# One weight split moved to the step ahead, and query pieces regrouped, in a DeltaNet and attention layer on eight cores

### What is the reference?

```python
n = -jnp.einsum('bhncd,bhnsd->bhncs', kb, k) * dec_strict
t = unit_lower_inverse(n)            # five squarings p @ p, t + t @ p
u = jnp.einsum('bhncs,bhnsd->bhncd', t, v * beta[..., None])
...
def step(state, xs):
    u_n, w_n, qk_n, qd_n, kd_n, gt_n = xs
    v_new = u_n - jnp.einsum('bhcd,bhde->bhce', w_n, state)
    o_n = jnp.einsum('bhcd,bhde->bhce', qd_n, state) + jnp.einsum('bhcs,bhse->bhce', qk_n, v_new)
    state = gt_n[..., None, None] * state + jnp.einsum('bhcd,bhce->bhde', kd_n, v_new)
    return state, o_n
...
a_qkv, a_z, a_decay, a_beta, b_q, b_k, b_v, gate_a, gate_b = jnp.split(x @ w_in, splits, axis=-1)
```

### Which lines change?

In `CUTS` the fifth round (`r == 4`) has one query piece in its first place and three in its second, where it had three and one. The unit `V_UNITS + 1` is rounded and subtracted at the end of step 6, right behind `V_UNITS`, and no longer in step 7; there the two calls that did it are left out for the last step, ahead of the split of `V_UNITS + 2`, which stays. In steps 0 to 6 `split_round(act, unit(h, 1))` and `split_rest(dve, unit(h, 1))` are as they were.

```diff
-        CUTS = (0, 4, 6, 12, 18, 24, 25, 26, 27, 28, 29, 30, 31, 32, 35, 36, 37, 38, PIECES)
+        CUTS = (0, 4, 6, 12, 18, 24, 25, 26, 27, 28, 29, 30, 31, 32, 33, 36, 37, 38, PIECES)
...
             copy_proj(act, h, K, 0)
-            split_round(act, unit(h, 1))
             if h == HEADS:
                 round_unit(k, act, V_UNITS + 2)
+            else:
+                split_round(act, unit(h, 1))
...
                 elif r == 4:
                     split_round(act, unit(h + 1, 0))
+                    if h == HEADS - 1:
+                        round_unit(k, act, V_UNITS + 1)
...
-            split_rest(dve, unit(h, 1))
             if h == HEADS:
                 rest_unit(k, dve, V_UNITS + 2)
+            else:
+                split_rest(dve, unit(h, 1))
...
             split_rest(dve, unit(h + 1, 0))
+            if h == HEADS - 1:
+                rest_unit(k, dve, V_UNITS + 1)
```

### Where does the old version spend its time?

How to read it: one execution, slowest core, us unless ns; L and a number is a source line. 1 busy time by engine, 2 the same in 40 slices (tenths; PEclk the granted TensorE clock), 3 DMA queues, 4 the chain that set the end, 5 groups by cost and what they waited for, 6 DMA issues and landing times.

```text
span 935.4 us, 16159 instructions; the slowest of 8 cores (923.7 to 935.4 us)
## 1 busy us (share of the span) xinstructions
PE 871.4 (93%) x5072; PEld 737.6 (79%) x5072; DVE 624.9 (67%) x976; ACT 507.8 (54%) x910; POOL 62.4 (7%) x68
## 2 busy tenths in 40 slices
PE   5999999999999999999779999999899899979996
PEld 4887888888888888888668788987677698758884
DVE  5466564766748667575654656776796775678887
ACT  5255355554555445455443327546777756656774
POOL 0020020200202002020020000001220000000000
PEclk9999799999999999999979999999999999979998
DMA  8500000101001000011020235555867999289993
GB/s 252 168 25 23 24 23 23 47 14 34 24 23 47 23 23 24 23 46 47 23 68 24 87 95 163 184 172 163 294 219 233 320 334 309 91 275 304 339 319 134
DMA packets 34113, 118.47 MB, mean 127 GB/s; under 512 B 4208, under 2 KB 5616, under 8 KB 34032
## 3 DMA queue, kind: packets, MB, share of 16 engines
q1 hardware_dynamic: 33024, 113.78, 37.4%
q0 software_dynamic: 1008, 3.67, 1.4%
HBM read 116.91 MB, written 0.52 MB: 126 GB/s over the span
## 4 chain that ended last, share of the span: by engine, by line
PE 80%; ACT 5%; issue 5%; DMA 5%; DVE 4%; POOL 0%; ACTq 0%; DVEq 0%; SPq 0%; POOLq 0%
PE PP L229 7%; PE PP L231 7%; PE PP L230 7%; PE PP L250 5%; PE PP L252 5%; PE PP L251 5%; PE DA L857 3%; DMA raw<-in_weights 3%; PE DB L857 2%; PE ai_p L230 2%; PE DC L870 2%; PE ai_p L231 2%; PE ai_p L229 2%; PE DA L543 2%; PE DA L800 2%
## 5 line engine op out<-in xcount | busy, mean ns | idle before, releaser
L224 DVE TENSOR_TENSOR wlo<-raw,whi 128x1024 fp32r<-128x1024 f32 x115 | 142.6, 1260 | 62.6 <-ACT whi L219 60.3
L219 ACT ACTIVATE whi<-raw 128x1024 fp32r<-128x1024 f32 x115 | 118.8, 1054 | 17.8 <-DMA raw<-in_weights 12.7
L229 PE MATMUL PP<-xh,whi 128*128 128x512 f32 (+2 forms) x320 | 126.9, 397 | 1.4 <-ACTq L1205 1.4
L231 PE MATMUL PP<-xh,wlo 128*128 128x512 f32 (+2 forms) x320 | 116.8, 365 | 0.0
L230 PE MATMUL PP<-xl,whi 128*128 128x512 f32 (+2 forms) x320 | 116.3, 363 | 0.0
L250 PE MATMUL PP<-whi,xh 128*128 128x512 f32 x166 | 69.9, 421 | 11.8 <-DVE wlo L224 9.6
L231 PEld LDWEIGHTS PP<-xh,wlo 128*128 128x128 f32 x320 | 61.0, 191 | 9.9
L229 PEld LDWEIGHTS PP<-xh,whi 128*128 128x128 f32 x320 | 61.4, 192 | 8.1 <-issue 1.5
L252 PE MATMUL PP<-whi,xl 128*128 128x512 f32 x166 | 66.7, 402 | 0.0
L251 PE MATMUL PP<-wlo,xh 128*128 128x512 f32 x166 | 66.6, 402 | 0.0
L230 PEld LDWEIGHTS PP<-xl,whi 128*128 128x128 f32 x320 | 61.5, 192 | 6.1
(11 more groups left out here) (414 smaller groups left out, 2078.7 us busy)
## 6 DMA issues: line engine op xcount, KB each, us to landing
raw<-in_weights SPq DMA_DIRECT2D x153, 512.0 KB, 4.9
pr<-in_weights SPq DMA_DIRECT2D x20, 512.0 KB, 9.1
oa<-in_weights SPq DMA_DIRECT2D x10, 512.0 KB, 8.3
qT<-in_weights SPq DMA_DIRECT2D x10, 512.0 KB, 8.7
ga<-in_weights SPq DMA_DIRECT2D x10, 512.0 KB, 7.0
xn<-in_x_frame SPq DMA_DIRECT2D x8, 512.0 KB, 11.5
turned_p<-in_ln_g POOLq DMA_DIRECT2D x3, 512.0 KB, 5.4
turned_p<-in_ln_b POOLq DMA_DIRECT2D x3, 512.0 KB, 7.4
```

What stands on the lines that cost most here:

```text
L219: act.activation(split_part(k, u, 0), tiles(k.raw[raw_slot(u)]), ACT.Copy).then_inc(k.w_rounded, 1)
L224: dve.tensor_tensor(split_part(k, u, 1), tiles(k.raw[raw_slot(u)]), split_part(k, u, 0).bitcast(F32), ALU.subtract).then_inc(k.w_split, 1)
L229: pe.matmul(out, w_hi, x_hi, start=first, stop=False)
L231: return pe.matmul(out, w_lo, x_hi, start=False, stop=last)
```

### What were the times without the change?

| what | value |
|---|---|
| median of 3 runs | 939.68 us (938.92 to 942.1) |
| the profiled execution | 936.43 us, span of its slowest core 935.4 us |
| spans of the cores | 923.7 to 935.4 us |
| TensorE busy | 871.4 us (93%) |
| VectorE, ScalarE busy | 624.9 us (67%), 507.8 us (54%) |
| share of the chain that ended last | PE 80%, ACT 5%, issue 5%, DMA 5%, DVE 4% |
| mean low-part subtraction (line 224), high-part copy (line 219) | 1260 ns, 1054 ns |
| granted TensorE clock, 457.5 to 466 us and 466 to 500 us | 1.00 and 0.80 |

### What happened to the run time?

Change in run time: -1.4%.

The kernel with the change takes 928.08 us (median of 4 runs) beside 939.3 us for the kernel before. The ratio is 0.9864, 95% interval 0.9836 to 0.9892: faster by 1.36%, or about 12.8 us of 939.3 (10.1 to 15.4 by the interval). In the profiled execution the cores span 916.5 to 924.7 us.

The account below looks back on a forecast made before the run. The prediction took TensorE to bound the DeltaNet part. Its terms, 6.8 us in the last step and about 4.2 us in the fifth round, sum to 11.0 of 939.68 us, giving 928.7 us, range 924.5 to 933.5 us.

Parts of the forecast that it names:

- The forecast was 4.2 us: Fifth round: two query pieces moved behind the squaring's transposes cut the state products' wait for ScalarE's copy; about 4.2 us.
- the last step's stand can be had in full up to the row transposes: Last step: the 7.75 us stand goes; row transposes start near 467.4 to 467.6 instead of 474.31 us.
- the moved copy on ScalarE is free: Step ahead of the last: ScalarE's 1.05 us copy fits its 2.5 us of idle time behind the fifth round.
- the moved subtraction pushes the query taps by 0.2 us: Step ahead of the last: VectorE's 1.2 us subtraction meets 1.04 us idle ahead of the query taps, pushing on about 0.2.
- the strict-mask additions some 7 us sooner: Last step: with the third unit split there alone, the strict-mask additions start some 7 us sooner.
- the two moved pieces bring the copies sooner and also fill the wait: Fifth round: transposes and ScalarE's copies come 0.75 us sooner, and the moved pieces of about 0.38 us fill the wait.
- the feared slower end: Transposes wait for ScalarE's copy every step, subtraction delays taps 1.2 us, early load collides: 943 us; chance of slower 0.03.
- the shift reaches the end: Behind the DeltaNet part TensorE stays busy and loads start when slots come free, so the shift should reach the end.
- The sum of 11.0 us: Whole kernel: 6.8 us from the last step plus about 4.2 us from the fifth round, off 939.68 us.
- the last step's term: Last step: splitting the second local-value unit in the step ahead gains 6.8 us.

### Why was the prediction right in its sum, and where its steps missed?

**The main cause, shown: TensorE, in its fixed order, stood 7.75 us at two pieces of local values whose weight unit was split too late, ahead of the row transposes (line 812) that the rest of the last step waits for.** With the split moved alone the kernel took 932.08 us beside 938.59 us (ratio 0.991), and the stretch from the step's key transposes to its value transposes shrank from 21.0 to 15.2 us. With nothing split elsewhere, and only these pieces put behind the row transposes, the stretch shrank to 16.4 us and the ratio was 0.9936. So 4.6 of the 5.8 us are the stand in TensorE's list. The other 1.2 us go with the unit's split that left the stretch, or with the two pieces, which with the later place alone stand behind the row transposes; no run parts the two.

**The second part, shown: in the fifth round the transposes come sooner.** The regrouped query pieces alone, one ahead of the fifth round's transposes and three behind, gave a ratio of 0.9936. TensorE's wait for ScalarE's copy of the new values fell from 4.6 to 0.3 us, and the last step's key transposes came 4.5 us sooner. The forecast was 4.2 us.

Point by point:

- That the last step's stand can be had in full up to the row transposes, as VectorE's decay rows release them at once: right. The transposes came 0.25 us behind the decay rows (457.95 us, rows ready at 457.53 + 0.17), and 6.9 us sooner behind the step's key transposes (core medians of their starts, 15.9 to 9.0 us).
- That the moved copy on ScalarE is free and the moved subtraction pushes the query taps by 0.2 us: right as to the copy, and the second cost did not come at all. With the split moved alone, the query taps began 0.1 us behind the copy that they read, as before, and the last step's key transposes came at 453.2 us, beside 453.4 us before.
- That this is worth 6.8 us, with the strict-mask additions some 7 us sooner: mis-sized, in two places. The additions came 5.8 us sooner (core medians, 17.9 to 12.1 us behind the key transposes), and so did the value transposes. What the sum left out is the third unit's subtraction, which stayed ahead of the additions in VectorE's list: it took 2.03 us, and on every core the additions began within 0.1 us of its end, where before they waited 4.2 to 5.3 us for ScalarE's copy. With both subtractions left there and the pieces put later, they began 1.2 us later still. The rounds behind the value transposes brought 1.6 us more, as the clock stayed up there on most cores, and the sum had no term for this.
- That the two moved pieces bring the copies sooner and also fill the wait: this is one effect and not two. With one piece moved in place of two the wait was still 2.4 us and the last step began 2.2 us sooner, half of the gain for half of the move. TensorE has the same four pieces ahead of the waiting product in every order; only the copy comes sooner. The size of the term, 4.2 us, did not count it twice.
- That the fifth round's transposes, moved ahead, might wait for ScalarE's copy in every step, as the feared slower end had it: they waited once, for 0.3 us.
- That the shift reaches the end: mostly. From the end of the last step to the end of the kernel the core medians are 414.9 us before and 416.5 us after. Single cores lie between 411.1 and 421.1 us in these two profiles, and ScalarE waits longer for weights: after, 11.9 + 13.1 us on core 6 behind 505 us, beside 9.7 + 6.4 us before. That the loads took 1.6 us back is argued, not shown; no run isolates it, and with the split alone the median was 416.4 us, with the pieces alone 415.9 us.

The sum of 11.0 us lies within the measured interval (928.7 of 939.68 us is a ratio of 0.988; measured 0.9864, or about 12.8 us). That it came so close is in part luck: 1.0 us too much in the last step's term stands against 1.6 us in the rounds that nobody forecast, and 1.6 us behind the last step were not kept.

**The clock.** In TensorE's windows (us; busy time and instructions of PE, PEld, DVE, ACT, POOL; granted clock, DMA share, GB/s) before, core 6, the clock is low twice in the last step. It falls within the stand of 7.75 us (1.00 up to 460 us, 0.50 from 462 to 471 us) and again in the rounds.

```profile
462.00:465.00 3.00, 0.00 (x0) 0.00 (x0) 1.85 (x1) 1.99 (x3) 1.90 (x1) 0.50 0.00 0
...
475.00:480.00 5.00, 3.66 (x22) 2.81 (x23) 4.44 (x7) 3.12 (x7) 0.04 (x1) 1.00 0.01 3
480.00:485.00 5.00, 4.91 (x24) 4.31 (x24) 0.54 (x2) 1.50 (x5) 0.00 (x0) 0.66 0.32 105
```

After, core 6, it is low once, at the row transposes, and the rounds have the full clock:

```profile
457.50:461.00 3.50, 3.05 (x15) 3.08 (x16) 2.07 (x2) 2.21 (x4) 1.90 (x1) 0.56 0.00 0
461.00:464.00 3.00, 2.34 (x13) 1.74 (x13) 3.00 (x12) 1.76 (x6) 2.79 (x3) 0.95 0.53 162
464.10:503.60 39.50, 36.53 (x266) 31.03 (x265) 20.65 (x47) 16.79 (x46) 0.25 (x3) 1.00 0.14 42
```

The same rounds took 41.1 us on this core before, at a mean of 0.96. On core 1 after, the row transposes ran at 1.00 and the low stretch came in the rounds, which then took 42.4 us:

```profile
457.00:461.00 4.00, 3.12 (x20) 2.54 (x20) 2.55 (x4) 2.52 (x6) 3.03 (x2) 1.00 0.00 0
...
470.00:475.00 5.00, 5.00 (x20) 4.51 (x21) 0.54 (x2) 1.14 (x4) 0.00 (x0) 0.50 0.31 105
```

0.50 is the 1.2 GHz level, 1.00 is 2.4 GHz. Before and after, the rounds took 39.4 to 39.6 us on the cores whose mean granted clock there was 1.00, 41.1 us at 0.96 and 42.4 to 42.6 us at 0.92, with 2.8 to 3.0 us of waits on each: the 1.6 us won there are the clock's. The rounds take over 40 us on six of eight cores before, on two of eight with the whole change and on none with the split moved alone. With only the query pieces regrouped (one and three, or two and two), where the long stand stays, they do on all eight. With only the value pieces put behind the row transposes, where TensorE stands for 3.05 us in place of 7.75, they do on six. So the low stretch in the rounds is rare where the split was moved, but what sets it off on a given core stays open; no run isolates the clock. The Trainium skill, "TensorE: Matmul & The Clock Gate", section "What's actually happening", says that the throttled state is the default and that activity releases it. The windows around the stand agree, with 1.00 before it and 0.50 at its end. The low stretch in the rounds does not follow from this: on core 1 after, the clock was 0.50 from 470 to 475 us while TensorE was busy for all 5.00 us.

### What carries over to other kernels?

When an engine's list is filled with other work, ask of each filler not only whether it fits the gap but whether its input is ready there: one whose input comes late holds everything behind it in the list, and here TensorE stood 7.75 us at two pieces that take 1.6 us (453.27 to 454.91 us after the change), and an earlier input won 5.8 us. The cure can be an earlier input or a later place for the filler, and the later place alone gave 4.6 of those 5.8 us. Where a result is handed to another engine and awaited back, put filler behind the handing over and not ahead of it: here one piece moved across in each step gave 2.2 us and two gave 4.5 us, when the wait was all but gone.

### What did the runs show of the hardware that was not expected?

VectorE's subtraction of a whole unit has a median of 1220 ns on core 6, but took 2.03 us in the last step after the change (459.10 us), where it started while GpSimd's product with two SBUF inputs (458.15 us, 1.90 us) was running; it ended 1.08 us behind GpSimd. Two in a row took 3.16 us with both units split there, beside 2.34 us in the step ahead, where GpSimd was idle. The Trainium skill, "SBUF — State Buffer", section "SBUF: two separate sides", says that VectorE with two SBUF inputs and a GpSimd instruction that reads SBUF take turns on a port pair that the first holds for its whole instruction. The times here agree: 1.08 us from GpSimd's end is near the 1.22 us of a subtraction by itself.

A row that looks slower can be a gain: the row transposes took 1.91 us before and 1.94 us after on the slowest cores, at the low clock both times, and still came 6.9 us sooner behind the step's key transposes (core medians of the last one's start, 16.9 to 10.0 us).
